# Third MLP's product stream: the order of operand-block loads and weight loads on the queue, and which engine adds one weight pair

## The diff under test

Operand blocks (0,0) were all twelve issued around the weight pairs 1 to 3; now the pairs 1, 2 and 3 stand between the first eight blocks, two by two, and blocks 8 to 11 follow behind the weight pairs 3 and 4. Blocks (1,0) were issued behind the weight pairs 3 to 8 and are now behind 7 to 12; blocks (1,1) move from behind 9 to 14 to behind 13 to 18. Weight pair v belongs to the steps 2v and 2v + 1, and block (1,0) k is first read in step 12 + k, block (1,1) k in step 24 + k. The sum of the weights of step 3 goes from VectorE to GpSimd.

```diff
--- before.py
+++ after.py
@@ -51,7 +51,7 @@
 
 def sum_on_vector(s):
 
-    return s // NK == 2 or s in (3, 5, 7, 9, 11)
+    return s // NK == 2 or s in (5, 7, 9, 11)
 
 
 
@@ -3876,12 +3876,16 @@
                         loads(widx["fa2_4_1"])
                     if v > 3:
                         weight_load(v)
+                    if v in (3, 4):
+                        for k in (2 * v + 2, 2 * v + 3):
+                            block_load(0, 0, k, pe("fa1_15 p6"))
+                    for k in (2 * (v - 7) % NK, 2 * (v - 7) % NK + 1):
+                        if 6 < v < 13:
+                            block_load(1, 0, k, pe("fa1_15 p7"), ac(f"S cp {k}"))
+                        elif 12 < v < 19:
+                            block_load(1, 1, k, pe("fa1_15 p3"), dv(f"S sT {NK + k}"), *([spilled("fa1_", 30)] if k > 9 else []))
                     for k in (2 * (v - 3) % NK, 2 * (v - 3) % NK + 1):
-                        if v < 9:
-                            block_load(1, 0, k, pe("fa1_15 p7"), ac(f"S cp {k}"))
-                        elif v < 15:
-                            block_load(1, 1, k, pe("fa1_15 p3"), dv(f"S sT {NK + k}"), *([spilled("fa1_", 30)] if k > 9 else []))
-                        elif 26 < v < 33:
+                        if 26 < v < 33:
                             block_load(0, 1, k, ac(f"S cp {2 * NK + k}"))
                     if 31 < v < 40:
                         k = v - 32
@@ -3909,13 +3913,10 @@
                     if (t, n) == ("fa1_", z - 1):
                         weight_load(0)
                     if (t, n) == ("fa1_", z):
-                        for k in range(4):
+                        for k in range(8):
                             block_load(0, 0, k, pe("fa1_15 p5"))
-                        weight_load(1)
-                        for k in range(4, NK):
-                            block_load(0, 0, k, pe("fa1_15 p5" if k < 8 else "fa1_15 p6"))
-                        weight_load(2)
-                        weight_load(3)
+                            if k in (1, 3, 5):
+                                weight_load((k + 1) // 2)
                     if t == "fup":
                         if n > ORD[t]:
                             spill(t, n - 1, hidden(t, n - 1)[0], dv(f"fups{n - 1}"))
```

## The program it belongs to

```python
h = rms_norm_3(x, norm2_pre) * (1.0 + scale2) + shift2
f = jnp.square(jax.nn.relu(h @ w_fc1)) @ w_fc2      # 1024 -> 4096 -> 1024
x = x + gate2 * rms_norm_3(f, norm2_post)
```

## Baseline

| | before |
|---|---|
| median of 3 runs | 3313.03 us (3308.84 to 3313.93) |
| profiled execution, its own time | 3316.2 us |
| span of the profile | 3314.2 us |
| TensorE busy | 3255.0 us (98%) |
| VectorE busy | 2008.5 us (61%) |
| ScalarE busy | 1299.0 us (39%) |
| GpSimd busy | 1288.5 us (39%) |
| chain that ended last | PE 90%, DVE 5%, ACT 2%, DMA 1%, POOL 1% |
| products of the stream, L842 | first at 2975.7 us, last at 3210.3 us |

### Profiler output for the unedited kernel

One profiled execution on the slowest core, in us unless ns is written; L12 is line 12 of the kernel. 1 busy time (PEld: TensorE's weight loads), 2 busy tenths in 40 slices (PEclk: granted clock), 3 DMA queues, 4 the chain that ended last, 5 costly groups with the idle time before them and its releaser, 6 DMA issues.

```text
span 3314.2 us, 40211 instructions
## 1 busy us (share of the span) xinstructions
PE 3255.0 (98%) x16118; PEld 2648.4 (80%) x16118; DVE 2008.5 (61%) x2966; ACT 1299.0 (39%) x2014; POOL 1288.5 (39%) x768
## 2 busy tenths in 40 slices
PE   8999999999999999998999999999999999999998
PEld 6788888888888878875687888888888888887887
DVE  4563347665564538577558888776536485655553
ACT  5332233333121221176535545521223364456652
POOL 3112324555353213231424554554212215555963
PEclk9999999999999999999999999999999999999999
DMA  3011312235554212111022222366111132247743
GB/s 111 31 58 65 127 51 96 110 117 191 177 206 165 96 39 70 57 66 42 5 98 70 77 82 90 107 230 231 58 59 45 39 133 108 110 158 241 238 149 121
DMA packets 142502, 358.36 MB, mean 108 GB/s; under 512 B 15958, under 2 KB 58726, under 8 KB 142188
## 3 DMA queue, kind: packets, MB, share of 16 engines
q1 hardware_dynamic: 142316, 355.79, 30.8%
HBM read 292.66 MB, written 63.09 MB: 107 GB/s over the span
## 4 chain that ended last, share of the span: by engine, by line
PE 90%; DVE 5%; ACT 2%; DMA 1%; POOL 1%; issue 0%; SPq 0%; POOLq 0%; DVEq 0%; ACTq 0%
PE ps L751 16%; PE ps L752 16%; PE ps L754 16%; PE ps L809 9%; PE ps L811 9%; PE ps L810 9%; PE ps L842 2%; PE ps L843 2%; PE ps L844 2%; PE ps L993 1%; PE ps L1216 1%; PE ps L784 1%; PE ps L786 1%; PE ps L785 1%; PE ps L1265 1%; PE ps L1249 1%
## 5 line engine op out<-in xcount | busy, mean ns | idle before, releaser
L3512 POOL TENSOR_TENSOR wlo<-raw,whi 128x1024 fp32r<-128x1024 f32 (+3 forms) x162 | 388.6, 2399 | 1174.8 <-ACT whi L1499 1174.8
L751 PE MATMUL ps<-HH,whi 128*128 128x512 f32 (+2 forms) x1520 | 607.1, 399 | 2.3 <-DVE HL L2358 1.4
L752 PE MATMUL ps<-HL,whi 128*128 128x512 f32 (+2 forms) x1520 | 597.1, 393 | 0.0
L1499 ACT ACTIVATE whi<-raw 128x1024 fp32r<-128x1024 f32 (+3 forms) x164 | 163.2, 996 | 817.3 <-PE ps L754 789.6
L754 PE MATMUL ps<-HH,wlo 128*128 128x512 f32 (+2 forms) x1536 | 476.6, 392 | 0.0
L3582 POOL TENSOR_TENSOR wlo<-raw,whi 128x512 fp32r<-128x512 f32 x188 | 275.0, 1464 | 281.4 <-ACT whi L1596 240.2
L754 PEld LDWEIGHTS ps<-HH,wlo 128*128 128x128 f32 (+2 forms) x1536 | 287.3, 187 | 66.0 <-issue 1.1
L751 PEld LDWEIGHTS ps<-HH,whi 128*128 128x128 f32 (+2 forms) x1520 | 285.0, 188 | 67.0 <-issue 3.0
L752 PEld LDWEIGHTS ps<-HL,whi 128*128 128x128 f32 (+2 forms) x1520 | 284.9, 187 | 61.9 <-issue 2.0
L2342 DVE TENSOR_TENSOR T<-T,ps 128x512 f32<-128x512 f32 (+1 forms) x254 | 174.3, 699 | 231.1 <-PE ps L811 192.4
L2342 DVE TENSOR_TENSOR X<-ps,X 128x1024 f32<-128x1024 f32 (+1 forms) x91 | 108.1, 1188 | 313.9 <-PE ps L754 296.8
(11 more groups left out here) (514 smaller groups left out, 6624.8 us busy)
## 6 DMA issues: line engine op xcount, KB each, us to landing
raw<-in_w_up SPq DMA_DIRECT2D x76, 512.0 KB, 4.1
WF<-in_w_fc SPq DMA_DIRECT2D x72, 512.0 KB, 4.5
raw<-in_w_in SPq DMA_DIRECT2D x62, 512.0 KB, 3.3
hsc<-T SPq DMA_DIRECT2D x62, 512.0 KB, 2.7
GF<-hsc SPq DMA_DIRECT2D x42, 512.0 KB, 5.8
raw<-in_w_down SPq DMA_DIRECT2D x40, 512.0 KB, 5.3
raw<-in_w_fc SPq DMA_DIRECT2D x40, 512.0 KB, 4.0
T<-in_w_ada SPq DMA_DIRECT2D x32, 512.0 KB, 3.8
```

The source lines that it names most:

```text
L751: e.matmul(o_[0:m, half(hf)], whi_[k], hi[k0 + k][:, half(hf)], start=first, stop=False)
L752: e.matmul(o_[0:m, half(hf)], whi_[k], lo[k0 + k][:, half(hf)], start=False, stop=False)
L1499: e.activation(whi_of(name), v3(raw_of(name), 2) if name in SPLIT else raw_of(name), ACT.Copy).then_inc(*ac.inc("hi " + name))
L3512: e.tensor_tensor(wlo_of(name), raw_of(name), whi_of(name).bitcast(F), SUB).then_inc(*po.inc("lo " + name))
```

## On the chip

Change in run time: +0.32%.

| | before | after |
|---|---|---|
| median of 9 runs, taken on the same chip | 3311.92 us | 3321.0 us |
| ratio, 95% interval | | 1.0032 [1.0022, 1.0042] |
| profiled execution: own time, span | 3316.2, 3314.2 us | 3321.0, 3319.0 us |
| first product of the stream starts | 2975.7 us | 2971.6 us |
| last product of the stream starts | 3210.7 us | 3215.5 us |

The change made the kernel slower, by 0.32% or about 10.6 us (0.0032 x 3311.9; the two medians differ by 9.1 us). The two spans differ by only 4.8 us, because in the profiled execution of before the untouched part ahead of the stream was 4.1 us longer: the first product started at 2975.7 us there, and at 2968.2 to 2972.4 us in the profiles of all seven other kernels here. One wait of TensorE far ahead of the stream, L902 on ScalarE's `MT`, took 6.2 us in that execution and 1.1 us in all the others.

What follows compares the result with a forecast made beforehand. TensorE, busy 98% of the span, was taken as the bound. Gaps of 3 + 3.5 us, less 0.5, plus 1 to 2 of low clock and about 0.5 at the begin: some 8 us, so 3320.5 us, 8 times in 10 between 3312 and 3327.

Steps and rivals of the forecast that it cites:

- main step: Third group of twelve steps: block (1,1) 0 lands too late for ScalarE's copy, stalling TensorE about 3 us at step 23.
- the later gaps: Third group of twelve steps: later weight pairs give 1.5 to 2 us at every second pair, twice; 3.5 us in the sum.
- The low clock: Behind the longest gap of the stream: products slowed by the low clock add 1 to 2 us.
- The begin: Start of the stream, as a whole: between -1 and +2 us; about 0.5 us in the sum.
- the wait ahead of step 3: Stream's begin: blocks 8 to 11 no longer precede the third weight pair, so step 3 loses its wait of about 1.2 us.
- the hidden tile's store: Stream's begin: blocks 6 and 7 stand ahead of this store, which sets the fifth weight pair, expected up to 1 us later.
- the old wait: A wait present before the change, subtracted from the forecast sum as 0.5 us.

## Review

### Why the prediction was right in its main step and off in others

The change moved operand loads behind weight loads in an in-order queue of issues, and one weight sum from VectorE to GpSimd; it made the kernel 10.6 us slower (ratio 1.0032), within the range forecast, 3312 to 3327 us, with a measured 3321.0 us. Below, the stream is the run of 84 steps of products in the third MLP's second matmul, seven products of twelve steps; blocks (1,0) and (1,1) are the operand blocks that the second and the third of the seven read.

**The main cause, forecast and shown.** The change costs time mainly because the blocks (1,1) are issued too late for their use. The prediction put the cost there, into the third product of the stream, where ScalarE's copy reads a block (1,1) as loaded: the block is issued behind the 1 MB pair of its own loop turn, lands about 7 us after the step that let the pair go, and holds up the copy and, since ScalarE works in order, the rounding of weights that had been there for long. GpSimd's low part of these weights comes late by that, and TensorE waits for it. With only those blocks issued late the kernel took 7.0 us more; with all of the change but them, 3.0 us more in place of 10.6, so they are worth 7.6 us. Issued two steps earlier they left 2.0 us of the 10.6, with an interval (-1.7 to 5.3) that holds zero. In the trace the forecast gap of about 3 us ahead of step 23 measured 3.1 us (the block landed 5.7 us after its issue, where 5.4 was taken; the forecast's own sum, 3037.3 + 5.4, gives 3042.7 and not 3042.9), and the steps 22 to 35 lost 7.8 us in all where they had lost 0.7.

**Why four steps are not enough.** From the end of step 19 to the start of step 23 TensorE needs 2.5 steps, 6.8 us, since the first and last two steps of a product are interleaved. The block was issued 1.0 us and landed 6.7 us after that end, and copy, two roundings and the low part cost 3.1 us more. With the blocks ahead of the weight pair, behind the same wait, they landed in 3.5 to 3.8 us instead of 5.0 to 5.5, and the gap fell to 0.6 us; but then the weights came late, and the third product still lost 2.8 us. With the blocks two steps earlier, still behind the weights, it lost 0.2 us. So at four steps either the blocks or the weights came late in the two orders tried; what decides is the distance against everything between issue and use. The Trainium skill, in "DMA: Bandwidth & Descriptors", section "Two DMAs through the same engine are not ordered", says that descriptors of one queue of one DMA engine start in order but are pipelined. The shorter landing with nothing ahead agrees with the order of starts: a block of 256 KB landed 1.2 to 2.0 us sooner without 1 MB ahead of it.

**A size that was off: the later gaps.** Forecast were 1.5 to 2 us at every second pair, twice; they were ahead of steps 27 and 31, at every second pair as forecast, but 1.2 us each, with 0.4 us more ahead of step 35. The issue times fit the four weight places: the pair in between waits for a step that ends ahead of the next gap, so it does not slip (the pairs 15, 16 and 17 were issued at 3049.5, 3055.0 and 3061.7 us, 5.4 and 6.7 us apart, where two steps undisturbed take 5.4).

**The low clock, forecast as 1 to 2 us.** Behind the gap of 2.9 us the products started 0.43 us apart instead of 0.23, and TensorE's granted clock was 0.76 on average from 3043 to 3050 us, which is part of the time at the lower of its levels, 1.2 GHz of 2.4; apart from the gap itself, the steps 22 and 23 lost 1.5 us. The Trainium skill, in "TensorE: Matmul & The Clock Gate", section "Wait — 56ns, not 53.3ns?", gives 426.7 ns from start to start for 512 columns at 1.2 GHz; the trace agrees with 0.43 us. So this term was sized rightly. It is not a fixed price of a wait, though: behind step 7's wait, 2.6 and 2.7 us from start to start, the low clock cost 1.7 us before and after the change. In the kernels with the blocks (1,1) ahead of their weights or two steps earlier, the same wait was 2.6 and 2.4 us, and it cost 0.1 us.

**The begin: its terms did not come out, and the sum is open.** Forecast was that the wait ahead of step 3 (1.4 us by product starts) goes and that the hidden tile's store comes up to 1 us later, between -1 and +2 us together. The wait went, but came back as 1.5 us ahead of step 4: block 4 now stands behind the third weight pair, and ScalarE's copy of it waited 1.9 us:

```profile
2975.37 0.60 ACT L1632 ACTIVATE ps<-GF 128x512 f32<-128x512 f32 x1 [1.94 <-DMA GF<-hsc]
```

Everything behind it on ScalarE slipped, the squares of the hidden tile and the rounding for step 4 too. The hidden tile's store was issued 1.0 us later by that, and took 1.0 us more behind the blocks 6 and 7 in the queue, so it landed 2.0 us later (15.3 instead of 13.3 us into the stream), twice the most that was forecast. It was not seen that the pair behind the store would then land 1.4 us sooner, in 5.02 instead of 6.42 us, with the blocks (1,0) out of its way. Together the begin lost 0.6 us more in the trace than before, within the forecast of -1 to +2 us but less than the scatter of single traces: four kernels that issue the same until step 8 has run lost 5.0 to 8.6 us there. How much this balance hangs on the blocks (1,0) is shown by the kernel with the new begin alone, (1,0) and (1,1) where they were: the gap ahead of step 7 was 4.9 us, and it took 6.6 us (3.3 to 9.9) more than before. With blocks 4 to 7 also put back ahead of their pairs that gap fell to 3.0 us, but the kernel was still 6.3 us slower in its timed runs. An estimated 3.0 us of this is low clock (mean granted clock of its runs 0.9931, of the kernel before 0.9940); the rest is open, and so is what the weight sum on GpSimd costs, which no run undid by itself.

**What was missed: a wait for a PSUM bank.** The prediction has no term for the late blocks (1,0) of the second product. They cost 1.3 us in its first ten steps. TensorE writes its sums to PSUM, and the second product waited until VectorE had emptied one of its banks. The timeline after the change, VectorE and TensorE:

```profile
3010.34 0.70 DVE L2342 TENSOR_TENSOR ps<-GXF,ps 128x512 f32<-128x512 f32 x1 [1.99 <-DMA GXF<-hsc]
...
3013.83 1.29 DVE L2710 TENSOR_SCALAR X<-ps 128x512 f32<-128x512 f32 x2 [0.24 <-ACT X L1652]
...
3014.66 0.47 PE L842 MATMUL ps<-HH,WR 128*128 128x512 f32 x1 [0.97 <-DVE X L2710]
```

VectorE's sum of two blocks waited 1.99 us for its block, and the negated copy that empties the first product's bank stands behind it in VectorE's order. It ran 42.2 us into the stream, before the change 39.1 us:

```profile
3014.85 1.29 DVE L2710 TENSOR_SCALAR X<-ps 128x512 f32<-128x512 f32 x2 [0.24 <-ACT X L1652]
```

The gap, 1.1 to 1.3 us, is in all four kernels with (1,0) late and in none of the others. The three of these whose blocks (1,1) came sooner again still lost 0.7 to 0.8 us in the steps 22 and 23, where a sum waits for a late block (1,0) too. No run has the blocks (1,0) late and nothing else, so what they cost in time by themselves is not shown.

**The account.** The stream took 8.9 us more: +0.6 at the begin, +1.3 in the second product for the PSUM bank, +4.6 in its last two steps (3.1 of gap, 1.5 of slower products; some 0.7 of it would be there from the blocks (1,0) alone), and +2.5 in the third (3.2 for the later gaps, less the old wait of 0.7, which went as forecast). The timed difference, 10.6 us (7.3 to 13.9), holds that. In times the parts do not add up: the late (1,1) alone cost 7.0 us and the new begin alone 6.6 us, both with (1,0) also late 10.6. The terms of the forecast, some 8 us in all, measured 7.7 us in the trace (3.1 + 3.2 - 0.7 + 1.5 + 0.6), and the missing one adds 1.3. That the forecast time, 3320.5 us, is only 0.5 us from the measured 3321.0 is luck: it stood on the three runs' median of 3313.0 us, where nine runs gave 3311.9, and the forecast change was some 8 us where 10.6 were measured.

### What to carry to other kernels

"Issued n steps ahead" means little by itself: count from the end of the step that lets the issue go, add the transfers that stand ahead of it in the same queue and all in-order work between the data and the engine that must not wait, and compare that with the n steps. Putting the small transfer that is wanted sooner ahead of the large one behind the same wait brought it 1.2 to 2.0 us earlier here, but the large one then came late and the third product still lost 2.8 us; two steps more of distance left 0.2 us. And where a load's reader works in order, look at what stands behind the reader: here weights long since loaded and a PSUM bank of the product before were the ones that came late.

### What the runs showed of the hardware that was not expected

The low clock is not bought by a wait of a given length. Behind waits ahead of step 7 of 2.6 and 2.7 us (from start to start, less a product) the next steps lost 1.7 us in two kernels, and behind 2.4 and 2.6 us they lost 0.1 us in two others; where the low clock came, 6 to 12 products started 0.43 us apart.

Putting the late blocks ahead of their weights was not a pure gain: the blocks landed in 3.5 to 3.8 us, but the 512 KB halves of the pair took 6.0 instead of 4.4 us (medians), and the waits moved to the weights.

The part of the kernel that was never touched is not steady at this scale: the stream's first product started between 2968.2 and 2975.7 us in the eight profiles, a spread nearly as large as the effect that was looked for. A part of it is the low clock: the mean granted clock ahead of the stream was 0.9948 in five of the eight and 0.9966 in the one that started at 2968.2 us, an estimated 15.4 and 10.2 us lost to it.
